# Expert layers of a two-layer block: gathered expert rows replaced by dense products with all experts

## The edit

Each expert of a layer is taken as row i and column j of a 128 by 128 grid. Without gathers, 64 pairs of tiles of `u` are multiplied with all 256 tokens (experts on partitions), the gelu is taken of all 16,384 by 256 products, and they are kept in SBUF (`tiles`, 128 KB per partition). VectorE's choices give i, j and gate for each token and place; these are turned, and for each token a product of two one-hot matrices (one weighted by the gates) gives its 128 by 128 matrix of weights. VectorE multiplies the tiles with it: eight tokens at once for the pairs that are there, pair by pair for the later ones. Then all tiles are multiplied with `v` into PSUM. The 28 first pairs precede the groups of tokens, 36 come between them. The attention is no longer beside the expert layer but between the two, both blocks together. The tables are laid out on the host so that each load is 1 MB of 8 KB per partition, into four homes.

```diff
-        rows = a["peer_uv_2"].rearrange("l e n -> (l e) n")
-        for n in range(4 * NSLOT):
...
-            pool.indirect_dma_start(
-                out=pair(n % PAIRS), out_offset=None, in_=rows,
-                in_offset=bass.IndirectOffsetOnAxis(ap=s_idx[:, c:c + 1], axis=0),
-            ).then_inc(pair_loaded[n % PAIRS], 16)
+        def load_uv(n):
+            if n >= UV_HOMES:
+                uv_done(n - UV_HOMES)
+            sp.dma_start(uv_home[n % UV_HOMES], a["uv_t"][n // (2 * TILE_PAIRS), n % (2 * TILE_PAIRS)])\
+                .then_inc(uv_loaded[n % UV_HOMES], 16)
 ...                                                        TensorE
+        def tile_pair(p, c):
+            w = have_uv().rearrange("p (s k n) -> p s k n", s=2, k=KD)
+            ps = psR[:, c % 4, :]
+            if 4 <= c < FIRST_PAIRS + 4:
+                pe.wait_ge(tile_stored, FIRST_PAIRS * p + c - 3)
+            elif c >= 4:
+                pe.wait_ge(tile_mixed, (TILE_PAIRS - FIRST_PAIRS) * p + c - FIRST_PAIRS - 3)
+            for s in range(2):
                 for k in range(KD):
+                    ins = pe.matmul(ps[:, s * T:(s + 1) * T], w[:, s, k, :], hT[:, k, :], start=(k == 0), stop=(k == KD - 1))
+        def group(p, g):
+            pe.wait_ge(slots_built, GROUPS * p + g + 1)
+            if g < 2:
+                pe.wait_ge(chosen_stored, TB * p + g + 1)
+            else:
+                pe.wait_ge(group_stored, GROUPS * p + g - 1)
+            slots = slots_of[g % 2]
+            for t in range(GROUP):
+                ins = pe.matmul(psF[:, g % 2, t * P:(t + 1) * P], slots[:, t, 0, :], slots[:, t, 1, :], start=True, stop=True)
+        def value_pair(p, c, blocks, last):
+            w = uv_home[(2 * TILE_PAIRS * p + TILE_PAIRS + c) % UV_HOMES].rearrange("p (s n) -> p s n", s=2)
+            for s in range(2):
+                j = 2 * c + s
+                for b in blocks:
+                    for f in range(2):
+                        ins = pe.matmul(psF[:, b, f * HALF:(f + 1) * HALF], tiles[:, j, b * P:(b + 1) * P],
+                                        w[:, s, f * HALF:(f + 1) * HALF], start=(j == 0), stop=(j == TILES - 1),
+                                        skip_group_check=True)
+        def experts(p):
+            for c in range(FIRST_PAIRS):
+                if c == CHOSEN_PAIR:
+                    turn_chosen(p, 0)
+                tile_pair(p, c)
+            turn_chosen(p, 1)
+            for g in range(GROUPS):
+                group(p, g)
+                for c in range(pairs_at(g), pairs_at(g + 1)):
+                    tile_pair(p, c)
...
 ...                                                        ScalarE
+        def group(p, g, j0):
+            act.wait_ge(group_mixed, GROUPS * p + g + 1)
+            act.activation(tiles[:, j0:, g * GROUP:(g + 1) * GROUP],
+                           psF[:, g % 2, :].rearrange("p (t j) -> p j t", t=GROUP)[:, j0:, :], ACT.Copy)\
+                .then_inc(group_stored, 1)
 ...                                                        VectorE
+        def build(p, g):
...
+            if g >= 2:
+                dve.wait_ge(group_full, GROUPS * p + g - 1)
...
+            link(dve.tensor_tensor(slots, count.unsqueeze(1).unsqueeze(1).to_broadcast([P, GROUP, 2, P]),
+                                   ijT[b][:, :, tokens].rearrange("p s t -> p t s").unsqueeze(3).to_broadcast([P, GROUP, 2, P]),
+                                   ALU.is_equal))
+            dve.tensor_tensor(slots[:, :, 0, :], slots[:, :, 0, :], gT[b][:, tokens].unsqueeze(2).to_broadcast([P, GROUP, P]),
+                              ALU.mult).then_inc(slots_built, 1)
+        def mix_group(p, g, j0):
+            dve.wait_ge(group_full, GROUPS * p + g + 1)
+            part = tiles[:, 0:j0, g * GROUP:(g + 1) * GROUP]
+            dve.tensor_tensor(part, part, psF[:, g % 2, :].rearrange("p (t j) -> p j t", t=GROUP)[:, 0:j0, :], ALU.mult)\
+                .then_inc(group_mixed, 1)
+        def mix_pair(p, c, done):
+            dve.wait_ge(tile_gelu, (TILE_PAIRS - FIRST_PAIRS) * p + c - FIRST_PAIRS + 1)
+            part = tiles[:, 2 * c:2 * c + 2, 0:done]
+            dve.tensor_tensor(part, part, psR[:, c % 4, :].rearrange("p (s t) -> p s t", s=2)[:, :, 0:done], ALU.mult)\
+                .then_inc(tile_mixed, 1)
+        def experts(p):
+            for b in range(TB):
+                for j in range(1 if p == b == 0 else 0, 4):
+                    choose(p, b, j)
+                    if b and j == 0:
+                        weigh(0)
+            dve.wait_ge(counted, 1)
+            build(p, 0)
+            weigh(1)
+            build(p, 1)
+            dve.wait_ge(tile_stored, FIRST_PAIRS * (p + 1))
+            for g in range(GROUPS):
+                mix_group(p, g, 2 * pairs_at(g))
+                if g + 2 < GROUPS:
+                    build(p, g + 2)
+                for c in range(pairs_at(g), pairs_at(g + 1)):
+                    mix_pair(p, c, GROUP * (g + 1))
 ...
         def tail():
-            beside = [first_choices(), attend(0), attend(1), finish_first()]
-            for phase in range(4):
...
+            experts(0)
+            attend()
+            experts(1)
...
```

More of the change, by code:

```diff
@@ L61, with pairs_at, query_units, tail_units @@
 HALVES = 3
[L62 to L68, removed]
-CONV_HOME, CONV_B_UNITS = (0, 1, 2, 3, 0, 1, 2, 3, 0, 1, 2, 1, 2, 1), 12
[L70 to L78, removed]
+TILES = NK
+TILE_PAIRS = TILES // 2
+FIRST_PAIRS = 28
+CHOSEN_PAIR = 14
+GROUP = 8
+GROUPS = T // GROUP
+UV_HOMES = 4
+AHEAD = 3
+CONV_HOME, CONV_B_UNITS = (0, 1, 2, 3, 0, 1, 2, 3, 0, 1, 2, 1, 2, 1), 12
+def pairs_at(g):
+    return FIRST_PAIRS + g * (TILE_PAIRS - FIRST_PAIRS) // GROUPS
+def query_units(p, b):
+    names = []
+    for c in range(PH):
+        names.append(("query", p, b, c))
+        if c % 2 == 0 and c:
+            names.append(("score", p, b, c // 2 - 1))
+    return names + [("score", p, b, PH // 2 - 1)]
+def tail_units():
+    names = []
+    for p in range(2):
+        for b in range(TB):
+            names += [("turn", p, b, g) for g in range(2)] + ([("keys", p)] if b == 0 else []) + query_units(p, b)
+        if p == 0:
+            for b in range(TB):
+                names += [("seen", b, g) for g in range(2)] + ([("v", j, 0) for j in range(4)] if b == 0 else [])
+            names += [("q", 0), ("k", 0), ("q", 1), ("k", 1), ("v", 0, 1), ("w", 0), ("q", 2), ("w", 1), ("k", 2), ("v", 1, 1),
+                      ("w", 2), ("q", 3), ("w", 3), ("k", 3), ("v", 2, 1), ("w", 4), ("v", 3, 1), ("w", 5), ("w", 6), ("w", 7)]
+            names += [("heads", b, g) for b in range(TB) for g in range(2)]
+    return {name: n for n, name in enumerate(names)}
+UNIT_AT = tail_units()
 PAIRED = FT // 2
@@ L88 @@
 TURNED_SUMS = {0: 12544, 2: 7168, 6: 6144}
[L90 to L107, removed]
 STAGES = [("ffn", 0), ("gla", 0), ("ffn", 1), ("kv", 0), ("ffn", 2), ("mla", 0), ("ffn", 3),
@@ L255, in _program @@
     c_w = view(6288, 24)
[L257 to L274, removed]
+    M_flat = M[:].rearrange("p s v n -> p (s v n)")
+    half_rows = [mring[:, 0], mring[:, 1], M_flat[:, 3072:5120].rearrange("p (k n) -> p k n", k=4)]
+    cond_row = [M[:, 0, 0, :], pdiag_brow[:, 0:1024]]
+    given_cols = pdiag_brow[:, 1024:1400]
     col_bias = given_cols[:, 0:264].rearrange("p (n v k) -> p n v k", n=11, v=3)
@@ L361, in _program @@
     state_ready = sem("state_ready")
-    idx_ready = sem("idx_ready")
+    counted = sem("counted")
+    uv_loaded = [sem(f"uv_loaded{i}") for i in range(UV_HOMES)]
+    value_used = sem("value_used")
+    tile_full = sem("tile_full")
+    tile_stored = sem("tile_stored")
+    tile_gelu = sem("tile_gelu")
+    tile_mixed = sem("tile_mixed")
+    chosen_ready = sem("chosen_ready")
+    chosen_full = sem("chosen_full")
+    chosen_stored = sem("chosen_stored")
+    slots_built = sem("slots_built")
+    group_full = sem("group_full")
+    group_mixed = sem("group_mixed")
+    group_stored = sem("group_stored")
+    experts_summed = sem("experts_summed")
     a_full = sem("a_full")
@@ L366, in _program @@
     d_stored = sem("d_stored")
-    chunk_loaded = [sem(f"chunk_loaded{i}") for i in range(9)]
-    o_used = sem("o_used")
+    query_loaded = [sem(f"query_loaded{i}") for i in range(PH)]
+    region_loaded = [sem(f"region_loaded{i}") for i in range(12)]
+    projected = sem("projected")
     values_ready = sem("values_ready")
@@ L377, in _program, with query_chunk, region @@
     first_summed = sem("first_summed")
[L378 to L386, removed]
-    stored = sem("stored")
[L389 to L402, removed]
+    stored = sem("stored")
+    def query_chunk(p, c):
+        if p:
+            return region((8, 9, 10, 11, 0, 1, 2, 3)[c])
+        if c == 0:
+            return mring[:, 0].rearrange("p k n -> p (k n)")
+        if c < 4:
+            return arena[:, 6400 + 2048 * (c - 1):6400 + 2048 * c]
+        if c < 6:
```

(373 more changed lines are left out.)

782 lines of the change are left out of this document (252 added, 530 removed).

## What the kernel has to compute

```python
def chunk(xc):                                    # 128 tokens
    q = (xc @ w_q).reshape(PEER_CHUNK, PEER_HEADS, 2, PEER_HALF)
    s = jnp.einsum('thpd,pnd->thpn', q, sub_keys).astype(jnp.float32)
    sv, si = lax.top_k(s, PEER_TOPK)
    cand_s = (sv[:, :, 0, :, None] + sv[:, :, 1, None, :]).reshape(
        PEER_CHUNK, PEER_HEADS, PEER_TOPK * PEER_TOPK)
    cand_i = (si[:, :, 0, :, None] * PEER_KEYS + si[:, :, 1, None, :]).reshape(
        PEER_CHUNK, PEER_HEADS, PEER_TOPK * PEER_TOPK)
    top_s, pos = lax.top_k(cand_s, PEER_TOPK)
    idx = jnp.take_along_axis(cand_i, pos, axis=-1)
    g = jax.nn.softmax(top_s, axis=-1).astype(xc.dtype)
    act = jax.nn.gelu(jnp.einsum('td,thkd->thk', xc, u[idx]), approximate=False)
    return jnp.einsum('thk,thkd->td', g * act, v[idx])
```

## Where the time went without the edit

| | before |
|---|---|
| median of three runs | 2718.53 us (2716.65 to 2719.03) |
| span of the profiled execution | 2714.2 us |
| PE / DVE / ACT / POOL busy | 89% / 71% / 23% / 25% |
| DMA moved | 931.73 MB, mean 343 GB/s, 670.65 MB of it on the gathers' queue |

### One profiled run, no edit

The page is one execution under the profiler, slowest core; times in us unless marked ns, Lnnn a source line. Parts: engine busy times, 40 slices in busy tenths (PEclk is TensorE's granted clock), DMA queues, the critical chain, the costliest instruction groups (busy, mean ns, idle before and its releaser), DMA issues. The chain is left out here.

```text
span 2714.2 us, 29086 instructions
## 1 busy us (share of the span) xinstructions
PE 2403.0 (89%) x10699; PEld 1562.3 (58%) x10699; DVE 1922.2 (71%) x4112; ACT 627.8 (23%) x1798; POOL 683.8 (25%) x698
## 2 busy tenths in 40 slices
PE   7999999999999999999998878877978789877776
PEld 6974559947984689588554424634536445432222
DVE  5886648777787577835788876677887868864444
ACT  2001211001001210000233333332333433332222
POOL 1110101000100011000353444344444444443332
PEclk9999999999999999999999999988999889999999
DMA  9885936865884298684899999999999999999997
GB/s 384 339 331 200 362 124 265 334 236 201 314 330 168 99 340 328 254 325 189 356 422 421 421 421 419 421 403 416 417 418 420 420 412 411 421 398 421 422 421 325
DMA packets 120532, 931.73 MB, mean 343 GB/s; under 512 B 15133, under 2 KB 16565, under 8 KB 20422
## 3 DMA queue, kind: packets, MB, share of 16 engines
q0 software_dynamic: 94032, 670.65, 61.0%
q1 hardware_dynamic: 26358, 259.23, 23.9%
HBM read 928.74 MB, written 1.09 MB: 343 GB/s over the span
## 5 line engine op out<-in xcount | busy, mean ns | idle before, releaser
L1464 PE MATMUL psF<-ring,p_diag 128*128 128x512 f32 x1792 | 866.7, 628 | 242.3 <-ACT p_diag L1924 242.3
L2894 DVE SCALAR_TENSOR_TENSOR ring<-ring,h 128x1024 f32<-128x1024 f32 x512 | 621.2, 1224 | 346.5 <-DMA ring<-in_peer_uv_dram,lamt 343.5
L751 POOL DMA_INDIRECT ring<-in_peer_uv_dram,lamt x512 | 591.0, 1154 | 964.5 <-PE psF L1464 760.0
L1464 PEld LDWEIGHTS psF<-ring,p_diag 128*128 128x128 f32 x1792 | 337.5, 198 | 701.2 <-ACT p_diag L1924 358.5
L1063 PE MATMUL psR<-hT,ring 128*128 128x256 f32 x1280 | 282.9, 379 | 0.0
L1063 PEld LDWEIGHTS psR<-hT,ring 128*128 128x128 f32 x1280 | 240.1, 190 | 31.0
L1915 ACT ACTIVATE small<-small 128x2 f32<-128x2 f32 x255 | 51.8, 203 | 820.1 <-DVE ring L2894 819.9
L579 POOL DMA_DIRECT2D mring<-in_mod_t_dram x80 | 42.9, 536 | 494.6 <-DVE mring L2193 494.6
L1924 ACT ACTIVATE p_diag<-ident,small 128x128 f32<-128x128 f32 x446 | 158.2, 395 | 8.3
L1918 ACT ACTIVATE small<-small,gout 128x1 f32<-128x1 f32 x510 | 122.3, 287 | 8.4
L579 POOL DMA_DIRECT2D M<-in_mod_t_dram x40 | 21.3, 533 | 401.1 <-DVE M L2193 371.2
(11 more groups left out here) (414 smaller groups left out, 3273.9 us busy)
## 6 DMA issues: line engine op xcount, KB each, us to landing
ring<-in_gu_t_dram SPq DMA_DIRECT2D x44, 2048.0 KB, 11.7
mring<-in_mod_t_dram POOLq DMA_DIRECT2D x80, 1024.0 KB, 7.2
M<-in_mod_t_dram POOLq DMA_DIRECT2D x40, 1024.0 KB, 7.8
ring<-in_down_t_dram SPq DMA_DIRECT2D x20, 2048.0 KB, 10.2
mring<-in_tail_w_dram SPq DMA_DIRECT2D x40, 1024.0 KB, 9.4
ring<-in_conv_in_t_dram SPq DMA_DIRECT2D x12, 2048.0 KB, 8.4
ring<-in_gla_in_t_dram SPq DMA_DIRECT2D x6, 2048.0 KB, 9.5
ring<-in_out_t_dram SPq DMA_DIRECT2D x6, 2048.0 KB, 8.6
```

What stands on the lines that cost most here:

```text
L751: pool.indirect_dma_start(out=pair(n % PAIRS), out_offset=None, in_=rows, in_offset=bass.IndirectOffsetOnAxis(ap=s_idx[:, c:c + 1], axis=0 ...
L1464: ins = pe.matmul(psF[:, b, f * HALF:(f + 1) * HALF], p_diag[:, n % PAIRS, :], row_v(n % PAIRS)[:, f * HALF:(f + 1) * HALF], start=(i == 0 ...
L2894: dve.scalar_tensor_tensor(row_u(c), row_u(c), 1.0, h[:, b, :], ALU.mult, ALU.mult, accum_out=p_dots[:, c:c + 1]).then_inc(dot_done, 1)
```

## Timing with the edit

The kernel now needs 29.7% more time.

The changed kernel takes 3524.06 us (3523.33 to 3524.9) against 2717.59 us before: the ratio is 1.2972, 95% interval 1.2954 to 1.2991. It is slower by 806 us; 2545 us were forecast.

A forecast was written before the change was run, and what follows sets the result against it. TensorE was to become the limit in place of DMA. Layer one was to end at 1848 us; attention 165, layer two 115 + 170 + 225, last norm and store 15 gave 2538, taken as 2545 us, range 2480 to 2650.

The forecast's parts named there:

- the price of a product: TensorE, each layer: 1024 products at 0.221 us, 512 at 0.437 us and 256 small ones, together 479 us.
- The transfers ceased to bind: Last half of the span: 512 gathers, about 1275 us, give way to 128 loads per layer, about 319 us, beside other work.
- the end of the convolution: Turn of block 1, at 1331 us before the change: estimated to come 8 us earlier without the rows.
- VectorE's choices: Ahead of the groups: about 17 us for two heads, eight take 137 us against some 135 us of other work; short wait.
- Queries and first pairs of layer one: Start of layer one, the queries and the first 28 pairs on TensorE: 130 us in the sum.
- first pairs of layer two: Start of layer two, ahead of its groups: 115 us in the sum.
- groups: Each layer, 32 groups of eight tokens, building and mixing on VectorE beside TensorE's products: 170 us.
- products with `v`: Last stage of each layer, called values in the forecast: 225 us a layer.
- from the end of layer one's products to the first pair of layer two, with attention and queries: Between the layers, attention no longer hidden: norms, projections, eight turns, output, norms and queries, about 165 us by estimate.
- VectorE's share of a group: Building and mixing one group of eight tokens costs VectorE about 5.1 us.
- The way in which it was to end slower: Groups do not overlap, each waiting for its building and mixing: 320 us more, about 2860 us; chance of slower 0.10.
- The forecast's near balance: In each group VectorE needs about 5.1 us while TensorE needs 5.0 us.

## Review

### Why the prediction was wrong

**The main cause.** The kernel is slower because the dense float32 products of the two expert layers keep TensorE busy for 967 us each, 1935 us in all (907 us in products with `u`, 901 us in products with `v`, 128 us in one-hot products, for both layers, by the sums of the groups), where the gathers that they replace needed about 1275 us of transfers (512 of 1 MB at 421 GB/s). The tail, from the turn of the second block of tokens by the identity to the end, grew from 1383 us (1331 to 2714) to 2198 us (1324 to 3522). With the products with `u` and `v` read as bfloat16 and nothing else changed the kernel took 2467.4 us, 1057 us less and 9% faster than before; with half of the products with `u` left out it took 3080.6 us, 443 us less, which is what their records take on TensorE (2048 at 0.216 us from start to start).

**The step that failed** is the price of a product. The forecast took the time of a record of float32 from the trace (0.221 us for 256 columns, 0.437 us for 512) and multiplied it by the number of products that the program calls, 479 us for a layer. But a float32 product is two records: the products with `u` are 2048 in the program and 4096 in the trace, and with 1024 of them left out 2048 records and 443 us went. The measured 967 us for a layer mean that 976 us were left out for the two. Of these 893 us show in the stages of the layers, 1928 us where 1035 were forecast. The rest is in part that pairs overlap on TensorE (one is busy for 7.07 us but starts 6.91 us after the last), and in part waits for VectorE that the forecast held and that vanish when TensorE takes longer; how much each makes is not shown. The trace of before had this in plain sight. Its page has the products of the `v` rows as

```profile
L1464 PE MATMUL psF<-ring,p_diag 128*128 128x512 f32 x1792 | 866.7, 628 | 242.3 <-ACT p_diag L1924 242.3
```

The program has TensorE add the `v` rows of 448 of the 512 places (the other 64 go to VectorE), in two halves: 896 products, not 1792. A count of records against a count in the source, before a price is taken per record, would have given TensorE about 1916 us (twice 958), the whole kernel about 3496 us (2538 and 958), and the verdict slower.

A product of 256 columns costs 0.432 us in float32 (two records of 0.216) and 0.114 us in bfloat16, 3.8 times less. A float32 record of 512 columns takes 0.429 us from start to start with the same weight load of 190 ns, so its price goes by the columns and not by the weight load. The Trainium skill, FP8 and Floating Point Precision, section TensorE Precision Notes, says "True FP32: 4 passes through PE array"; the ratio of 3.8 agrees, if a bfloat16 product is one pass.

**What was right.** The transfers ceased to bind, at 1 to 191 GB/s in the tail; TensorE became the limit; the end of the convolution came 7 us earlier, where 8 were forecast. VectorE's choices were sized well: one for two heads, forecast at 17 us, took 15.7 us (1995.2 to 2010.8 us in the kernel that reads bfloat16).

That they fitted beside the first 28 pairs with a wait of 3.2 us is in part luck, as the pairs took twice the forecast. In layer one of the kernel after VectorE had been done with them for 52.6 us:

```profile
1554.12 0.60 ACT L1911 ACTIVATE big<-psR 128x512 f32<-128x512 f32 x1 [6.31 <-PE psR L1504]
...
1556.03 0.31 ACT L1920 ACTIVATE gout<-gout 128x128 f32<-128x128 f32 x1
1556.37 0.28 DVE L2807 TENSOR_REDUCE small<-gout 128x8 f32<-128x128 f32 x1 [52.64 <-ACT gout L1920]
...
1557.28 0.33 PE L1512 MATMUL psF<-ident,lamt 128*128 128x128 f32 x1 [3.19 <-DVE gout L2809]
```

The 3.2 us are no wait for choices: ScalarE takes the exponentials of the gates (L1920) only after the gelu of the last pair (L1911), and VectorE's last small steps follow. With half of the products with `u` left out, where a pair took about the forecast's time (3.45 us), the choices ended 2 us before the last pair and the wait was again 3.2 us. With the products read as bfloat16 they came too late, and TensorE waited 16.9 us.

**Terms of the sum, forecast and measured.** Queries and first pairs of layer one 130 and 234 us (1324 to 1558), first pairs of layer two 115 and 198 us (2563 to 2761); in each layer groups 170 and 307 us, products with `v` 225 and 441 us; from the end of layer one's products to the first pair of layer two, with attention and queries, 165 and 257 us (2306 to 2563). Those of the layers lie on the same side for one reason, since they are made of float32 products. In the attention and the queries TensorE is busy for 226.7 of 264 us, 207 us of it in products that are two records each as well; half of that is 104 us, and the term was 92 us short. As the forecast gave this term as one sum, it is likely but not shown that the doubling is all of it. VectorE's share of a group was put at 5.1 us, though its own elements (4,072 at 1.2 us per 1,024) make 4.8; where VectorE set the pace of the groups, with products read as bfloat16, they took 4.6 us each. The attention, formerly hidden beside the gathers, stands bare now, as forecast; but it is not the main cause. Without those 257 us the kernel after would still take some 3267 us.

**The way in which it was to end slower**, with every group of tokens waiting for its own building and mixing, did not happen. With the one-hot matrices built twice, 146 us more on VectorE, the kernel took 3525.5 us, 1.5 us more; TensorE has no idle time in the groups (307 of 307 us). There VectorE had time to spare. The forecast's near balance was met more closely with half of the products with `u` left out: the 32 groups took 182.5 us, VectorE was busy for 147 of them, and TensorE again for all.

### What to carry to other kernels

Before a price per record of the profile is multiplied by a number of calls of the program, count both for one line that is already there; for float32 products on TensorE the trace shows two records for a call. A dense product over all experts replaces gathers only if its cost on TensorE, in the type that it really runs in, is below the transfers that it saves: 1935 us against 1275 us here. An engine that was beside the bottleneck is to be costed anew as the bottleneck, with everything that formerly hid beside it.

### What was not expected of the hardware

The upper halves of float32 words, read in place as bfloat16 with a step of two elements, were multiplied at 0.114 us for 256 columns, and a weight load of this kind took 97 ns where one of float32 took 190. In that kernel the products with `v` wait for loads, and eight that took 1.97 us elsewhere took 3.60 us right after a wait of 3.95 us. The granted clock in those 3.60 us was 0.50, the lower of its two levels (1.2 and 2.4 GHz); from 1594 to 1781 us it was 0.89 on average. In the kernel after, where TensorE never waits in the products with `v` of layer one (440 of 440 us busy), it was 1.00.
